# A hybrid conv, gMLP and sparse-attention layer: second norm by chunks, mean matmuls inside products, another layout of the mixing's scratch, and 1088 columns

### What is the reference?

```python
mod = silu(c) @ w_ada + b_ada                  # shifts, scales, gates, one set per request
h = rms_norm(x, g_norm1) * (1 + sc1) + sh1
a_in, b_in, q, k, v, qi, ki, wi, gl = split(h @ w_in)
a = a_in[:, :D] * sigmoid(a_in[:, D:])         # conv branch, causal depthwise conv of 31
y_a = silu(layer_norm(dwconv(a))) @ w_pa
z = gelu(b_in); u = z[:, :D]                   # gMLP branch
y_b = (u * spatial_gate(layer_norm(z[:, D:]), w_s, b_s)) @ w_pb   # masked 128x128 mixing, 8 groups
q, k = rms_norm(q, g_q), rms_norm(k, g_k)      # per head of 128
o = attention over the top keys of an indexer (qi, ki, wi)
y_c = o @ w_pc
m = gates[0] * y_a + gates[1] * y_b + gates[2] * y_c
x = x + g1 * (m @ w_o)
h2 = rms_norm(x, g_norm2) * (1 + sc2) + sh2
x = x + g2 * (relu(h2 @ w_1 + b_1)**2 @ w_2 + b_2)
```

### What was edited?

The last chunk of a product is computed on 360 columns. The third conditioning step stands before the index-key product, the fourth after its second row. The head means (of squares of keys and queries) are issued in the middle of the next product, and two pairs of places in st take turns. u_d is stored by channel group, so that a group is loaded as contiguous rows; y has three places in st, its transposed form is copied back into the same place and stored from there, and the waits for those stores stand later. The second norm goes by chunks of 364 columns: the last output tile gives up each chunk as it ends, the mean takes seven summed rows and the eighth's squares as two matmuls, VectorE does shift and scale of odd rows and ScalarE of even ones, and the first two MLP tiles run row by row together, with the weights of the second in a free part of xf.

```diff
+        def width(c):
+            return min(CW, TOK - CW * c)
+        def norm_bank(c):
+            return (aux[:, 0, 0:CW], aux[:, 1, 0:CW], acc[:, 0, CH - 1, 0:CW])[c]
+        def early_weights(p, k):
+            return xf[:, p, FG - 1, P * k:P * (k + 1)]
         def y_place(g):
-            return st[:, g % 2, :]
+            return st[:, (4, 0, 1)[g % 3], :]
# GpSimd
+            split_tile(N_MLP, N_MLP // 2 + 1, N_MLP % 2)
+            add_squares(KT // 2 - 1, 0)
...
+            nc.gpsimd.tensor_tensor(early[1], raw[:, N_GRP % 2], early[0].bitcast(F32), ALU.subtract).then_inc(w_split, 1)
+            for c in range(CH):
+                for k in range(KT):
+                    pool.wait_ge(h_hi, KT + KT * c + k + 1)
+                    nc.gpsimd.tensor_tensor(xb[:, 1, k, span(c)], st[:, (4, 2)[k % 2], span(c)], xb[:, 0, k, span(c)].bitcast(F32),
+                                            ALU.subtract).then_inc(h_lo, 1)
# ScalarE
             def load_u(g):
-                act.dma_start(flat(u_back(g)[:, 0:SEQ], P), u_d[0:TT, :, P * g:P * (g + 1)].rearrange("t p c -> p t c"))\
-                    .then_inc(u_ld[g % 2], 16)
+                act.dma_start(u_back(g)[:, 0:SEQ], u_d[g, :, 0:SEQ]).then_inc(u_ld[g % 2], 16)
...
             for g in range(KT):
                 act.wait_ge(yt_tr, g + 1)
...
-                act.dma_start(flat(yb_d[g, :, 0:SEQ], P), cols).then_inc(yb_st, 16)
-                act.dma_start(yb_d[g, :, SEQ:TOK], vt[:, TT, P * g:P * g + DEC]).then_inc(yb_st, 16)
+                act.dma_start(yb_d[g, :, 0:TOK], y_out(g)).then_inc(y_sem(g), 16)
...
+            def rounded_row(c, k):
+                m = KT * c + k
+                act.wait_ge(xn_ok, KT + m + 1)
+                if k % 2 == 0:
+                    if k:
+                        act.wait_ge(h_lo, KT + m - 1)
+                    for a, b, g in batches(c):
...
+                        ins = nc.scalar.activation(st[:, 4, a:b], st[:, 0, a:b], ACT.Identity,
+                                                   bias=mod[:, g, M_SH2 + k:M_SH2 + k + 1], scale=gain2[:, g, k:k + 1])
+                    ins.then_inc(h_ok, 1)
+                    act.wait_ge(h_ok, KT + m // 2 + 1)
+                nc.scalar.activation(xb[:, 0, k, span(c)], st[:, (4, 2)[k % 2], span(c)], ACT.Copy).then_inc(h_hi, 1)
# VectorE
+            def refined_root(c):
+                dve.wait_ge(rt_ok, c + 2)
+                y, t = st[:, 3, span(c)], st[:, 0, span(c)]
+                step(nc.vector.scalar_tensor_tensor(t, norm_bank(c), EPS, y, ALU.add, ALU.mult))
+                step(nc.vector.scalar_tensor_tensor(t, t, -0.5, y, ALU.mult, ALU.mult))
+                nc.vector.scalar_tensor_tensor(root_bank(c), t, 1.5, y, ALU.add, ALU.mult).then_inc(rt_fine, 1)
+                dve.wait_ge(rt_fine, c + 2)
+            def normed_row(c, k):
+                m = KT * c + k
                 if k > 1:
-                    dve.wait_ge(h_ok, KT + k - 1)
-                nc.vector.tensor_tensor(chunks(stage(2 * (k % 2))), chunks(x1T[:, k, :]), product(0), ALU.mult).then_inc(xn_ok, 1)
+                    dve.wait_ge(h_lo if k % 2 else h_hi, KT + m - 1)
+                ins = nc.vector.tensor_tensor(st[:, k % 2, span(c)], x1T[:, k, span(c)], root_bank(c), ALU.mult)
+                if k % 2:
+                    step(ins)
+                    for a, b, g in batches(c):
+                        a, b = CW * c + a, CW * c + b
+                        ins = nc.vector.tensor_scalar(st[:, 2, a:b], st[:, 1, a:b], gain2[:, g, k:k + 1],
+                                                      mod[:, g, M_SH2 + k:M_SH2 + k + 1], ALU.mult, ALU.add)
+                ins.then_inc(xn_ok, 1)
# TensorE
+            def mean_of(c):
+                pe.wait_ge(sq_add, 2 * KT + 1)
+                pe.wait_ge(sq_ok, 2 * KT + c)
+                nc.tensor.matmul(norm_bank(c), mean_d[:, :], st[:, 2, span(c)], start=True, stop=False)
+                nc.tensor.matmul(norm_bank(c), mean_d[:, :], st[:, 1, span(c)], start=False, stop=True).then_inc(sq_mm, 1)
...
             def gemm(n, s, x, m=P, nk=KT, within=None):
...
+                        if within is not None and c and k == nk // 2:
+                            within(c)
                         for p, (w, half) in enumerate(((whi, 0), (whi, 1), (wlo, 0))):
...
+                            last = nc.tensor.matmul(acc[0:m, s, c, 0:width(c)], w[:, s, k, 0:m],
+                                                    x[:, half, k, CW * c:CW * c + width(c)],
...
             conditioning(0)
             conditioning(1)
+            conditioning(2)
             for k in range(KT):
...
-                if k in (1, 3):
-                    conditioning(k // 2 + 2)
+                if k == 1:
+                    conditioning(3)
...
-                    gemm(2 * i + (N_Q + j), (N_Q + j) % 2, xa)
-                    head_means(2 * i + (NKV + j - 1))
+                    gemm(2 * i + (N_Q + j), (N_Q + j) % 2, xa, within=lambda c: head_means(2 * i + (NKV + j - 1), c - 1))
...
-            gemm_as_ready(N_MLP, N_MLP % 2, xb, h_lo, KT)
+            pe.wait_ge(w_split, N_GRP + 1)
+            for c in range(CH):
+                for k in range(KT):
+                    if c == 0 and k == 2:
+                        mean_of(CH - 1)
+                    pe.wait_ge(h_lo, KT + KT * c + k + 1)
+                    for n in (N_MLP, N_GRP):
+                        for p, half in ((0, 0), (0, 1), (1, 0)):
+                            w = (whi, wlo)[p][:, n % 2, k, :] if n == N_MLP else early_weights(p, k)
+                            last = nc.tensor.matmul(acc[:, n % 2, c, 0:width(c)], w, xb[:, half, k, CW * c:CW * c + width(c)],
+                                                    start=(k == 0 and half + p == 0), stop=(k == KT - 1 and p == 1))
```

More of the change, by code:

```diff
@@ L1037, in _, with qk_out, qk_logs, qk_root @@
             root_of_tokens(1, 0, 4)()
-            def qk_tile(n, s, idx):
+            def qk_out(n, s, idx, parity):
+                line, squares = pair_of(parity)
                 act.wait_ge(prod, n + 1)
                 round_next(n, s)
[L1042 to L1045, removed]
+                wait(act, qk_ok, idx - 1)
+                nc.scalar.activation(chunks(line), product(s), ACT.Copy)
+                nc.scalar.activation(chunks(squares), product(s), ACT.Square).then_inc(ev_act, 1)
+            def qk_logs(idx, parity, which):
+                _, squares = pair_of(parity)
+                for c in ((0, 1), (2,))[which]:
                     act.wait_ge(qk_mm, CH * idx + (c + 1))
-                    nc.scalar.activation(st[:, 2, CW * c:CW * (c + 1)], aux[:, c % 2, 0:CW], ACT.Ln,
+                    nc.scalar.activation(squares[:, CW * c:CW * (c + 1)], aux[:, c % 2, 0:CW], ACT.Ln,
                                          bias=eps[:, 0:1]).then_inc(qk_rt, 1)
+            def qk_root(idx, parity):
+                _, squares = pair_of(parity)
                 act.wait_ge(qk_rt, CH * idx + CH)
-                nc.scalar.activation(stage(3), stage(2), ACT.Exp, scale=-0.5).then_inc(qk_ri, 1)
-            act.wait_ge(tl_st, 48)
+                nc.scalar.activation(squares, squares, ACT.Exp, scale=-0.5).then_inc(qk_ri, 1)
+            def qk_norm(idx, parity):
+                qk_logs(idx, parity, 0)
+                qk_logs(idx, parity, 1)
+                qk_root(idx, parity)
+            act.wait_ge(out_dma, 16 * 5)
             for j in range(NKV):
@@ L1091, in u_prefetch, with last_logs, last_query @@
+            def last_logs():
+                qk_logs(NKV + H - 1, 1, 0)
+            def last_query():
+                qk_logs(NKV + H - 1, 1, 1)
+                qk_root(NKV + H - 1, 1)
+                query_out(H // 2 - 1, 1)
             def u_prefetch():
@@ L1209, in branch_pair @@
                         nc.scalar.activation(xb[:, 0, bass.ds(2 * i + j, 1), :], st[:, 4:5, 0:NT], ACT.Copy).then_inc(m_hi, 1)
+            for k in range(3):
+                act.wait_ge(yb_st[k], (64, 32, 32)[k])
             act.wait_ge(o_lo, len(ATT))
@@ L1242, in _ @@
[L1242 to L1255, removed]
+            act.dma_start(x1T[:, :, :], xT_d).then_inc(ml_ld, 16)
@@ new lines, in squares @@
+            def squares(i, j):
+                act.wait_ge(ev_dve, 2 * i + (3 * KT + j + 1))
+                act.wait_ge(sq_add, 2 * i + (KT + j + 1))
+                nc.scalar.activation(st[:, j:j + 1, 0:NT], x1T[:, bass.ds(2 * i + j, 1), :], ACT.Square).then_inc(sq_ok, 1)
+            with act.Fori(0, KT // 2 - 1) as i:
+                for j in range(2):
+                    squares(i, j)
+            squares(KT // 2 - 1, 0)
+            act.wait_ge(br_lo, 2 * KT)
+            nc.scalar.activation(st[:, 3, 0:1], eps[:, 0:1], ACT.Ln).then_inc(rt_ln, 1)
@@ new lines, in _ @@
+            last_squares(0)
+            log_of_mean(0)
+            root_of_mean(0)
+            last_squares(1)
+            for c in range(CH):
+                for k in range(KT):
```

(129 more changed lines are left out.)

193 lines of the change are left out of this document (111 added, 82 removed).

### What does the profiler show before the change?

The page is one execution under the profiler, slowest core; times in us unless marked ns, Lnnn a source line. Parts: engine busy times, 40 slices in busy tenths (PEclk is TensorE's granted clock), DMA queues, the critical chain, the costliest instruction groups (busy, mean ns, idle before and its releaser), DMA issues.

```text
span 2570.4 us, 35623 instructions
## 1 busy us (share of the span) xinstructions
PE 2412.6 (94%) x13638; PEld 2211.1 (86%) x13638; DVE 1240.7 (48%) x2173; ACT 719.1 (28%) x940; POOL 1171.2 (46%) x583
## 2 busy tenths in 40 slices
PE   4889999999999999878999999996999999999999
PEld 3758999999987799744549999995999999999988
DVE  3269999999994332227762472215222212212212
ACT  3243222544324435536551221004110110110110
POOL 2411222888857411112324575556554454454452
PEclk9889999999999999988999999998999999999999
DMA  8011333322345312281005565410111011011012
GB/s 305 20 40 62 110 122 98 101 85 90 97 135 184 92 49 94 80 201 35 17 4 173 187 226 161 165 46 27 30 50 54 29 49 53 29 49 53 29 45 86
DMA packets 252503, 228.97 MB, mean 89 GB/s; under 512 B 13208, under 2 KB 223234, under 8 KB 252155
## 3 DMA queue, kind: packets, MB, share of 16 engines
q1 hardware_dynamic: 198528, 135.48, 17.8%
q10 hardware_dynamic: 53883, 92.29, 11.0%
HBM read 174.44 MB, written 53.30 MB: 89 GB/s over the span
## 4 chain that ended last, share of the span: by engine, by line
PE 74%; issue 12%; DVE 5%; POOL 4%; ACT 3%; DMA 2%; ACTq 0%; POOLq 0%; DVEq 0%
PE acc L1890 60%; PE acc L2060 7%; POOL wlo L655 1%; DVE mx L1690 1%; PE acc L2193 1%; PE acc L2168 1%; PE acc L1902 1%; PE aux L2180 1%; DVE probs L1686 1%; DVE st L1686 1%; DMA st<-in_w_dw_dram 1%; DMA x1T<-xT_d 1%; PE acc L1951 0%; POOL wlo L669 0%; ACT acc L808 0%
## 5 line engine op out<-in xcount | busy, mean ns | idle before, releaser
L1890 PE MATMUL acc<-xa,whi 128*128 128x364 f32 x3408 | 850.2, 331 | 2.6 <-POOL wlo L669 1.6
L1890 PEld LDWEIGHTS acc<-xa,whi 128*128 128x128 f32 x3408 | 605.5, 189 | 10.9 <-issue 6.7
L1890 PE MATMUL acc<-xa,wlo 128*128 128x364 f32 x1704 | 561.5, 330 | 0.0
L1890 PE MATMUL acc<-xb,whi 128*128 128x364 f32 x2160 | 535.7, 329 | 3.2 <-POOL wlo L618 3.2
L615 POOL TENSOR_TENSOR whi<-raw,one 128x512 fp32r<-128x512 f32 (+2 forms) x133 | 204.7, 1539 | 415.8 <-PE acc L1890 360.4
L1890 PE MATMUL acc<-xf,whi 128*128 128x364 f32 x1536 | 381.6, 329 | 6.3 <-issue 6.3
L1890 PEld LDWEIGHTS acc<-xb,whi 128*128 128x128 f32 x2160 | 383.6, 188 | 3.5 <-POOL wlo L618 3.5
L1890 PE MATMUL acc<-xb,wlo 128*128 128x364 f32 x1080 | 355.3, 329 | 0.0
L1890 PEld LDWEIGHTS acc<-xa,wlo 128*128 128x128 f32 x1704 | 321.8, 189 | 0.0
L669 POOL TENSOR_TENSOR wlo<-raw,whi 128x1024 fp32r<-128x1024 f32 x68 | 165.2, 2430 | 292.9 <-ACT whi L932 234.3
L1890 PEld LDWEIGHTS acc<-xf,whi 128*128 128x128 f32 x1536 | 273.8, 189 | 6.6 <-issue 6.6
(11 more groups left out here) (312 smaller groups left out, 2862.0 us busy)
## 6 DMA issues: line engine op xcount, KB each, us to landing
raw<-in_w_in_dram SPq DMA_DIRECT2D x88, 512.0 KB, 3.8
wmod<-in_w_ada_dram SPq DMA_DIRECT2D x32, 512.0 KB, 4.4
raw<-in_w_dram SPq DMA_DIRECT2D x32, 512.0 KB, 3.9
raw<-in_w_dram SPq DMA_DIRECT2D x64, 256.0 KB, 2.7
gate_d<-st ACTq DMA_DIRECT2D x24, 546.0 KB, 2.9
st<-gate_d ACTq DMA_DIRECT2D x24, 546.0 KB, 4.9
m_d<-st ACTq DMA_DIRECT2D x16, 546.0 KB, 3.6
st<-m_d ACTq DMA_DIRECT2D x16, 546.0 KB, 5.3
```

Source lines behind the costliest of these rows:

```text
L1890: last = nc.tensor.matmul(acc[0:m, s, c, 0:CW], w[:, s, k, 0:m], x[:, half, k, CW * c:CW * (c + 1)], start=(k == 0 and p == 0), stop=(k == ...
```

### How long did it take before?

| what | value |
|---|---|
| median of three runs | 2567.43 us |
| time of the profiled execution | 2572.29 us |
| its span | 2570.4 us |
| TensorE matmuls busy | 2412.6 us (94%) |
| VectorE busy | 1240.7 us (48%) |
| ScalarE busy | 719.1 us (28%) |
| GpSimd busy | 1171.2 us (46%) |
| the chain that ended last | TensorE 74%, issue 12%, VectorE 5%, GpSimd 4%, ScalarE 3%, DMA 2% |
| matmuls of the products, from xa, xb and xf, 364 columns | 3408 + 1704 + 2160 + 1080 + 1536 + 768 |

### What did the forecast say?

The prediction took the kernel as bound by TensorE wherever fed, the change acting mostly where it is not. Its terms, 6.5 + 11 + 5 + 12 + 16 = 50 us, gave 2517, stated as 2520 us with stalls, range 2500 to 2541.

### What happened to the run time?

Run time went down by 1.3%.

The kernel after takes 2537.94 us (median of four runs, 2537.16 to 2541.66) against 2567.14 us (median of four, 2566.47 to 2575.48); the ratio of the runs is 0.9874, with a 95% interval of 0.9858 to 0.989. That is 29 us less by the medians and 32 by the ratio, inside the range that was forecast and 18 us above its most likely value.

A forecast was written before the change was run, and what follows sets the result against it.

The forecast's parts named there:

- The columns: Projections: 3552 matmuls shrink from 364 to 360 columns, 1.8 us for each group of three... 6.5 us less in all.
- Conditioning: Index-key product: with the third and fourth conditioning earlier, it ends near 78 instead of 89.3 us, 11 us less.
- Mixing: Between 1115 and 1170 us: contiguous loads, three places for y and a later wait for stores give 12 us.
- Keys and queries: From 900 to 1067 us: means inside the next product hide most of it and of the serial root, 5 us less.
- Second norm: From last output tile through norm and two MLP tiles: chunks take 53 us instead of 69, 16 us less.
- the output tile with its means: In the chunked norm stretch: about 18 us to the end of the last output tile, means included.
- the new wait for the third tile's weights: Before the third MLP tile: 4.5 us, as its weights can be split only once the first has left the buffer.
- 31 us for both MLP tiles at GpSimd's and VectorE's row rate: First two MLP tiles, behind the last output tile: 31 us together, paced by those two engines' time per row.

### Why the prediction held, and where it was wrong

The kernel became 29 us faster because TensorE waits less, in two stages above all: it stood still for 133 us of the profiled span instead of 158. With the mixing alone put back as it was, the kernel took 2547.85 us (ratio to the kernel before 0.9918, where all of the change gives 0.9874); with the conditioning alone put back, 2550.94 us (0.9919). These two are some 20 us or more of the 29 to 34 us. The narrower products give 6 to 7, the second norm 2 to 6, keys and queries about 3 to 4; the parts were measured to within 4 to 7 us each and add up within that.

**The forecast as a whole.** It was 2520 us with a range of 2500 to 2541; measured were 2537.94. The direction and the range held. The sum was 50 us, and 29 came. The step that failed is the second norm, which gave 2 to 6 of its 16 us.

**The columns, right.** Forecast: 3552 matmuls shorter by 4 columns at the price per column of a whole matmul, 6.5 us. In a stretch without gaps, 504 matmuls took 83.88 us before and 83.55 or 83.59 after, 0.6 ns a matmul; times 10,656 that is 6 to 7 us. In the MLP less of it is seen (708.19 us for 4248 matmuls, 694.33 for 4176, 0.44 ns each), since that stretch now begins after a pause of 5 us, with the clock granted at 0.51 from 1767 to 1773 us. With only the second norm put back, where that pause is missing, the 4248 took 704.58 us, 0.85 ns less each than before.

**Conditioning, right.** Forecast: eight rows at ScalarE's pace, the index-key product ends near 78, 11 us gained. In the profiled execution it ends at 80.8 instead of 89.3, 8.5 us. In five further kernels with the same conditioning it ended at 76.7 to 81.0, and with the conditioning alone put back at 89.4, so the gain is 8 to 13 us and the 11 lie within it; what decides where in this range an execution falls, no run shows. The lead reached the end: nothing later took it back, and at the value products it was 11.4 us with the columns. Part of it goes with the clock. The windows from 54 to 90 us, before and after (length, then PE, PEld, DVE, ACT and POOL busy, granted clock, DMA share, GB/s):

```profile
54.00:90.00 36.00, 25.17 (x158) 18.63 (x159) 6.76 (x11) 18.14 (x24) 18.83 (x9) 0.76 0.19 43
```

```profile
54.00:90.00 36.00, 29.06 (x177) 24.36 (x178) 14.34 (x19) 20.02 (x26) 24.36 (x10) 0.91 0.28 75
```

TensorE was granted 0.76 of full speed before, when it was busy for 25.2 of the 36 us, and 0.91 after, when it was busy for 29.1; in the two kernels whose product ended first it was 1.00. The median matmul of that product took 503 ns before and 330 after. The Trainium skill, TensorE: Matmul & The Clock Gate, section What's actually happening, gives two levels, 1.2 GHz for an idle array and 2.4 GHz for a busy one; a share between a half and one is then a mixture of the two, and the longer matmuls at the lower share agree with it.

**Mixing, right in size, half right in its reasons.** Forecast: contiguous loads, three places and a later wait for stores, 12 us. The stage went from 44.9 to 33.2 us, 11.7. But the contiguous loads are hardly part of it: with only the old layout of u's scratch in DRAM put back, so that u is loaded in pieces of 512 bytes, the stage took 34.4 us. By the traces two things made it. The first group no longer waits for the last stores of u: from the first mixing matmul to VectorE's first product went 6.9 us before (1106.0 to 1112.9) and 2.4 after (1091.9 to 1094.3). That product in VectorE's timeline, before and after:

```profile
1112.94 1.28 DVE L1646 SCALAR_TENSOR_TENSOR st<-acc,par,st 128x1024 f32<-128x1024 f32 x1 [25.55 <-DMA u_d<-st]
```

```profile
1094.27 1.28 DVE L1757 SCALAR_TENSOR_TENSOR st<-acc,par,st 128x1024 f32<-128x1024 f32 x1 [12.04 <-PE acc L2294]
```

And from there a group takes 3.8 us instead of 4.7, since its load of u, from issue to VectorE's product with it, takes 4.0 to 4.3 us instead of 5.7 to 7.1 for most groups: the stores of y, taken from a tile in pieces, landed in 6.8 us and shared the DMA engines, 94% busy at 201 GB/s; as contiguous rows they land in 3.1 to 4.4, and the stage moves 275 GB/s at 83%. With the whole mixing put back, stores, loads and waits, the stage took 44.8 us. Stores and waits were not run apart, so how the 12 us divide between them rests on the traces alone. With the pauses went clock, 0.84 granted before and 0.98 after. The Trainium skill, DMA: Bandwidth & Descriptors, section Specifications, puts the least size for full rate at 512 bytes a piece; the loads of u in such pieces land in 3.7 us against 3.5 for whole rows, and the trace agrees. For the stores of y it is less clear: in pieces of 512 bytes, each followed by a small store in pieces of 256, they landed in 6.8 us against 3.1 to 4.4 as whole rows, and no run parts the two.

**Keys and queries, right in direction, wrong in place.** Forecast: the means are hidden in the next product, and most of the root behind them too, 5 us. The means' 1.3 us stayed, and the wait for them too: a query product came every 13.6 us with the means behind it and every 13.95 with them inside. With the means of the last chunk issued late in the product, their logarithm, the root, the next head's rounding, copy and square on ScalarE and its two parts on VectorE form a loop that is longer than the product, and TensorE waits 0.8 us in each for the squares. What was gained, 3 to 4 us, was gained around the token group behind the queries: before its first matmuls TensorE stood still for 6.2 us, until ScalarE had copied and squared the last head, and 1.8 us more within the group, and in the kernel after for 1.9 us in all. With the old arrangement alone put back the kernel took 2540.81 us, 3 us more than the kernel after, with overlapping intervals.

**Second norm, wrong: 16 us forecast, 2 to 6 measured.** The stretch from the last output tile to the third MLP tile went from 69.0 to 65.2 us; forecast were 53. With the second norm alone put back the kernel took 2543.38 us, 5 us more than the kernel after, and of the 3.9 us won in the stretch the third MLP tile gives back 1.7, as its first matmuls run at the lower clock. Of its parts, the output tile with its means took 16.3 us (1704.5 to 1720.8) against 18 forecast, and the new wait for the third tile's weights 5.0 against 4.5. The part that failed is "31 us for both MLP tiles at GpSimd's and VectorE's row rate". The two tiles took 44 us, from 1720.8 to 1764.4. The rate of the busiest engine, GpSimd's 0.96 us a row, was not what paced the rows. An odd row has one place before its shift and one behind it, and its first step waits until GpSimd has read the row two back. In the second chunk the steps are product 0.53, shift 0.78, copy 0.51 and remainder 0.97 us, and with the hand-offs two rows take 3.0 us; in the third, where the shift is done in two parts, it takes 1.25 us and two rows 3.4. TensorE needs 2.0. The shift itself is longer beside GpSimd's remainder: it took 0.47 and 0.66 us in the two chunks where GpSimd was idle. With a second place for each, in rows of the tile for the hidden units that stand empty there, and nothing else changed, the kernel took 2527.72 us (ratio 0.9843 against 0.9874), both tiles 32 us, the stretch 53.9 us, and a pair 2.1. These are the 31 and the 53 us of the forecast: its rates were right, and what it left out was the number of places. That the places paced the rows is thus shown; what is left of the waits in both, 3.8 us, stands behind ScalarE's logarithms and roots. Its table load takes 1.28 us each time, which the Trainium skill, ScalarE: Activation LUTs, section What ACT_TABLE_LOAD costs, states as 1283 ns, and the trace agrees; a drain of 1.38 us that it adds is not seen here, where the next activation begins 0.02 us behind the load.

### What carries over to other kernels?

The rate of a pipeline over several engines is not that of its slowest engine but the larger of that and the round trip through each buffer, divided by the number of its places: add up the steps from the write of a place to its release before you count on overlap, and give a second place where the sum is over the pace you want. A lead won in an early stage reaches the end only if nothing later takes it back, as here nothing did; look at the same milestone in both traces, stage by stage, and in more than one execution, since here one milestone moved by 4 us in kernels that run the same code up to it. Look at the stores where a load is late: here stores in pieces and later loads went together (6.8 and 5.7 to 7.1 us before, 3.1 to 4.4 and 4.0 to 4.3 after), and contiguous loads alone gave 1 us.

### What was not expected of the hardware?

- Issuing a store of 32 KB behind one of 512 KB that is taken in pieces held ScalarE's queue for 1.5 to 2.7 us where the pair stood directly behind the loads, and for 0.6 us in the last two groups, where no load stood before it (kernel before). Contiguous stores of 544 KB took 0.33 to 0.43 us to issue.
- The split of the third tile's weights on GpSimd (128x1024, remainder) took 3.28 us beside the end of VectorE's square and the additions behind it, and 2.40 us with VectorE at rest; that square took 1.87 us beside GpSimd's split, against 1.30 in the kernel before with GpSimd at rest. The Trainium skill, GPSIMD Engine Reference, section Specifications, names contention with VectorE's instructions in a 2-port mode or with two SBUF inputs, and the square is one of the latter: the trace agrees. The 0.9 us are part of the 5.0 us that TensorE waits for the third tile.
